# Convolution taps of the second channel group moved up by one to three units in an eight-core hybrid decoder layer

**Profiler page.** The page is one execution under the profiler, slowest core; times in us unless marked ns, Lnnn a source line. Parts: engine busy times, 40 slices in busy tenths (PEclk is TensorE's granted clock), DMA queues, the critical chain, the costliest instruction groups (busy, mean ns, idle before and its releaser), DMA issues.

```text
span 320.1 us, 4359 instructions; the slowest of 8 cores (315.6 to 320.1 us)
## 1 busy us (share of the span) xinstructions
PE 296.4 (93%) x1700; PEld 200.8 (63%) x1700; DVE 165.4 (52%) x199; ACT 131.9 (41%) x208; POOL 119.1 (37%) x93
## 2 busy tenths in 40 slices
PE   0689999999999989999979999999999999999991
PEld 0566666654677656656457767777835888888331
DVE  0799967637942810798368324357477412210202
ACT  1634422126107348712644567562436643432102
POOL 5799998500353336794023612268000000000010
PEclk9999999999999999999979999999999999999996
DMA  5998857888277464666899957869699999999922
GB/s 89 360 294 310 272 200 262 284 239 266 74 256 262 80 195 187 201 199 199 283 294 349 303 137 205 278 214 328 206 297 269 361 334 307 316 336 330 335 101 66
DMA packets 23539, 79.04 MB, mean 247 GB/s; under 512 B 2784, under 2 KB 2912, under 8 KB 23520
## 3 DMA queue, kind: packets, MB, share of 16 engines
q1 hardware_dynamic: 22768, 77.34, 75.4%
q10 hardware_dynamic: 752, 1.43, 2.1%
HBM read 78.24 MB, written 0.52 MB: 246 GB/s over the span
## 4 chain that ended last, share of the span: by engine, by line
PE 84%; DVE 8%; DMA 3%; ACT 2%; issue 1%; SPq 0%; ACTq 0%
PE bank L414 14%; PE bank L416 12%; PE bank L415 12%; PE bank L446 12%; PE bank L693 9%; PE bank L682 5%; PE bank L556 4%; PE bank L595 3%; PE bank L596 3%; PE bank L593 3%; DMA raw_ring<-in_x 3%; PE bank L568 2%; DVE xT_lo L1141 2%; DVE w_hl_ring L1149 1%; PE bank L490 1%; DVE h_own L1272 1%
## 5 line engine op out<-in xcount | busy, mean ns | idle before, releaser
L414 PE MATMUL bank<-xT_hi,w_hl_ring 128*128 128x512 f32 x128 | 52.0, 406 | 13.0 <-DVE w_hl_ring L1167 11.1
L415 PE MATMUL bank<-xT_lo,w_hl_ring 128*128 128x512 f32 x128 | 50.5, 394 | 0.0
L416 PE MATMUL bank<-xT_hi,w_hl_ring 128*128 128x512 f32 x128 | 50.4, 394 | 0.0
L1055 POOL TENSOR_TENSOR u_hl<-u,u_hl 128x512 fp32r<-128x512 f32 x8 | 16.7, 2090 | 68.8 <-ACT u_hl L739 68.8
L414 PEld LDWEIGHTS bank<-xT_hi,w_hl_ring 128*128 128x128 f32 x128 | 24.4, 191 | 26.4 <-DVE w_hl_ring L1167 11.1
L446 PE MATMUL bank<-raw_ring,own_g 128*64 128x512 f32 x164 | 40.1, 601 | 0.0
L1149 DVE TENSOR_TENSOR w_hl_ring<-raw_ring,w_hl_ring 128x1024 fp32r<-128x1024 f32 x15 | 25.0, 1664 | 23.4 <-ACT w_hl_ring L739 23.4
L1119 POOL TENSOR_TENSOR y<-y,gain_out 128x512 f32<-128x512 f32 x1 | 1.3, 1272 | 83.5 <-ACT junk L739 83.5
L1296 DVE TENSOR_TENSOR qk_lo<-bank,qk_hi 128x512 fp32r<-128x512 f32 x16 | 11.0, 690 | 34.4 <-ACT qk_hi L739 34.4
L416 PEld LDWEIGHTS bank<-xT_hi,w_hl_ring 128*128 128x128 f32 x128 | 24.3, 190 | 5.3
L415 PEld LDWEIGHTS bank<-xT_lo,w_hl_ring 128*128 128x128 f32 x128 | 24.5, 191 | 4.7
(11 more groups left out here) (199 smaller groups left out, 556.2 us busy)
## 6 DMA issues: line engine op xcount, KB each, us to landing
raw_ring<-in_Q SPq DMA_DIRECT2D x16, 512.0 KB, 6.8
raw_ring<-in_ZL SPq DMA_DIRECT2D x16, 512.0 KB, 6.2
raw_ring<-in_KT SPq DMA_DIRECT2D x11, 512.0 KB, 6.5
raw_ring<-in_ZA SPq DMA_DIRECT2D x9, 512.0 KB, 8.4
raw_ring<-in_XB SPq DMA_DIRECT2D x8, 512.0 KB, 5.8
raw_ring<-in_OL SPq DMA_DIRECT2D x8, 512.0 KB, 6.4
raw_ring<-in_OA SPq DMA_DIRECT2D x8, 512.0 KB, 19.2
raw_ring<-in_x SPq DMA_DIRECT2D x7, 512.0 KB, 7.7
```

What stands on the lines that cost most here:

```text
L414: nc.tensor.matmul(dst, a_hi, b_hi, start=start, stop=False)
L415: nc.tensor.matmul(dst, a_hi, b_lo, start=False, stop=False)
L416: return nc.tensor.matmul(dst, a_lo, b_hi, start=False, stop=stop)
```

**Starting point.**

| | us |
|---|---|
| median of 3 runs | 321.43 (321.35 to 322.22) |
| the profiled execution | 321.81 |
| its span (core 5, the slowest) | 320.1 |
| spans of the eight cores | 315.6 to 320.1 |
| TensorE busy | 296.4 (93%) |
| VectorE busy | 165.4 (52%) |
| ScalarE busy | 131.9 (41%) |
| GpSimd busy | 119.1 (37%) |

**Task.**

```python
h = rmsnorm(x, norm_g)
q, k, v, f_logit, z_attn, x_lru, z_lru = split(h @ w_in)
attn = forgetting_attention(q, k, v, log_sigmoid(f_logit + b_f))
attn = rmsnorm(attn, attn_norm_g) * silu(z_attn)
u = causal_depthwise_conv(x_lru, conv_w, conv_b)      # y[t] = sum_k w[k] x[t-3+k] + b, width 4
r = sigmoid(u @ w_r + b_r); i = sigmoid(u @ w_i + b_i) # one 128x128 block per channel block
a = exp(-8 * r * softplus(-lam))
h_t = a_t * h_{t-1} + sqrt(1 - a_t**2) * i_t * u_t     # scan over the 512 tokens
lru = rmsnorm(h_t, lru_norm_g) * silu(z_lru)
out = rmsnorm(x + concat(attn, lru) @ w_out, final_norm_g)
```

**Change tried.** Three things move, and no instruction is added or left out.

- The taps of the second channel group are no longer tied to `KT` 0, 1, 2 and `ZA` 1, 2, 3, but to a table: those of groups 4 and 5 at `ZL` 14, `ZL` 15, `KT` 0, those of 6 and 7 at `KT` 2, `ZA` 1, `ZA` 2.
- On ScalarE `begin_u(6)` and `begin_u(7)` go from `ZA` 0 to `KT` 0, `u_hi(4)` with the table's Sigmoid from `ZA` 1 to `ZA` 0; on GpSimd `u_lo(4)` from `ZA` 1 to `ZA` 0.
- The turn of the second key slice, `turn_keys(1)`, goes behind `own_step("ZA", 1, 4)` on TensorE, and its two parts, `qk_hi_part(1)` and `qk_lo_part(1)`, from `KT` 2 to `ZA` 1.

```diff
+        TAPS_B = {("ZL", 14): ((4, 5), (1,)), ("ZL", 15): ((4, 5), (2,)), ("KT", 0): ((4, 5), (3,)),
+                  ("KT", 2): ((6, 7), (1,)), ("ZA", 1): ((6, 7), (2,)), ("ZA", 2): ((6, 7), (3,))}
...
             turn_keys(0)
             keys(2)
+            own_step("ZA", 1, 4)
             turn_keys(1)
-            own_step("ZA", 1, 4)
             keys(3)
...
-                if (kind, i) == ("KT", 2):
+                if (kind, i) == ("ZA", 1):
                     qk_hi_part(1)
...
-                if (kind, i) == ("ZA", 0):
+                if (kind, i) == ("KT", 0):
                     begin_u(6)
                     begin_u(7)
-                if (kind, i) == ("ZA", 1):
+                if (kind, i) == ("ZA", 0):
                     u_hi(GROUP)
 
                     activate(rstd_y[:], ones[:, 0:1], ACT.Sigmoid)
...
-                if (kind, i) == ("ZA", 1):
+                if (kind, i) == ("ZA", 0):
                     u_lo(GROUP)
...
-                if (kind, i) == ("KT", 2):
+                if (kind, i) == ("ZA", 1):
                     qk_lo_part(1)
...
-                if kind == "KT" and i < CONV_W - 1:
-                    convolve((4, 5), (i + 1,))
-                if kind == "ZA" and 1 <= i < CONV_W:
-                    convolve((6, 7), (i,))
+                if (kind, i) in TAPS_B:
+                    convolve(*TAPS_B[kind, i])
```

**Predicted.** The prediction took TensorE's waits as the bound, chiefly 2.29 us ahead of gates_b(4) and the clock fall behind it. Gains of 2.20 + 1.52 = 3.7 us took 321.4 to 317.7 us, 8-in-10 range 316.9 to 319.3.

**After the run.** Change in run time: -1.1%.

The changed kernel takes 318.0 us (median), against 321.43 before: ratio 0.9892, 95% interval 0.9852 to 0.9931. Two more series of it gave 318.41 beside 321.48 (0.9908, 0.9894 to 0.9923) and 317.91 beside 321.57 (0.9897, 0.9874 to 0.9921). So it is 3.1 to 3.7 us faster; 317.7 was forecast. One of the first six executions took 363.6 us, with the granted clock of four cores at 0.82 to 0.85; such executions come with the kernel before too (365.6 and 367.4 us), and ratios and comparisons leave them out (the median of the other five is 317.8).

A forecast was written before the change was run, and what follows sets the result against it.

The forecast's parts named there:

- What bounded the kernel: TensorE's chain of waits; where the change works, chiefly 2.29 us idle ahead of gates_b(4), with group 4's third tap late.
- The gap, 2.20 forecast: At gates_b(4): start moves from 163.12 to 160.92, gaining 2.20 us; bounds some 1.2 to 2.9.
- ScalarE's sum: ScalarE's queue added up from turn_keys(0) at 156.0 through the key copies to the gate at 160.9 us.
- The 0.7 us by which `turn_keys(0)` was to move: begin_u(6) and begin_u(7) ahead of key unit 1's copy delay turn_keys(0) by 0.7 us; bounds nothing to 1.5.
- I named the copies as what ends last ahead of the gate: At gates_b(4): key unit 3's copy done at 160.8, the gate 0.10 behind; TensorE's gap at most 0.2 us.
- The clock, 1.52 forecast: Behind gates_b(4): without the long wait no clock fall on the slowest core, gaining 1.52 us; bounds 0 and 1.52.
- Next to be late, `pick_h(0)`: VectorE's pick ahead of gate 4's Sigmoid and qk_hi(2): 0.1 to 0.2 us to spare, nothing counted.
- The table load: On ScalarE ahead of key unit 2's copy: 1.28 us, copy 1.41 behind its start; the skill's sum would gain only 0.8.
- The sum, 3.7 us: Whole kernel, slowest core: 2.20 + 1.52 = 3.7 us, taken from the median 321.4 to give 317.7 us.
- 305.3 everywhere: Sign expected after the change: every core's span, less its wait for the first operands, comes to 305.3 us.
- Rivals: Four alternatives: clock fall stays, 319.2 (0.09); wait handed on, 318.7 (0.05); gain absorbed, 321.4 (0.02); slower, 322.9 (0.02).
- Rival 2: Wait handed on: begin_u costs its whole 1.5, or late pick_h(0) delays turn_keys(3); price 1 us, 318.7 us, chance 0.05.

The follow-up runs named there:

- Experiment 3: Kernel before, with only VectorE's taps of groups 4 and 5 moved up to ZL 14, ZL 15, KT 0; 318.71 us, ratio 0.9905.
- experiment 1: Kernel before, with nine unread matmuls filling TensorE's wait ahead of gates_b(4); 320.24 us, ratio 0.9961.
- (2): Changed kernel, with TensorE made to wait for pick_h(0) ahead of gates_b(4); 321.45 us, ratio 0.9997.
- experiment 4: Changed kernel, with turn_keys(1), qk_hi_part(1) and qk_lo_part(1) back in their former places; 319.07 us, ratio 0.9913.

**Why the prediction was right.**

- **What bounded the kernel:** one wait at `gates_b(4)`, for the late third tap. Experiment 3 moves only that, and 1.53 of 2.26 us come.
- **The gap, 2.20 forecast:** 2.26 on every core. From `turn_keys(0)` to the gate ScalarE's sum gave 4.92 us, and 4.92 it is. The 0.7 us by which `turn_keys(0)` was to move came as 0.64 (1.62 us behind `ZA` 0 for 0.98), with a wait of 0.57. One step missed by a hair: I named the copies as what ends last ahead of the gate. The gate starts 0.96 us behind the `ZA` step, as the fillers of experiment 1 do, which wait for nothing; so TensorE's own work sets it now, 0.13 us behind the last copy's end.
- **The clock, 1.52 forecast:** right for cores that fell, as filling the wait (1) and putting it back (2) show. That a wait of this size brings the fall on one core and not on another is seen, not explained. Of 16 profiled cores of the kernel before 11 fell, none of 24 of the changed kernel in this stage.
- **Next to be late, `pick_h(0)`:** in the changed kernel it isn't (ScalarE idles 0.29 us ahead of `qk_hi(2)`, 0.1 to 0.2 were forecast); 1.3 us later, in experiment 4, it is.
- **The table load:** the row of 1.28 us carried the sum. The Trainium skill's drain of some 1380 ns behind it ("ScalarE: Activation LUTs", "What ACT_TABLE_LOAD costs") doesn't show: after the change, too, the next copy starts 158.78 - 157.37 = 1.41 us behind the load's start, the tiny Sigmoid included.
- **The sum, 3.7 us:** 3.4, 3.1 and 3.7 in three series. The term that was a little too large is the step from one core to the slowest of eight. I took the whole fall off the slowest core and nothing else into account. Over all executions compared the mean core went from 317.9 to 314.9, so by 3.0 us. About two thirds of the cores had fallen (11 of 16 in the profiles, 66% by their mean clocks), and 2.26 + 1.52 x 0.66 is 3.3; early waits take a part of it back, as the 24 profiled cores of the changed kernel average 305.5 us less first wait, for 305.1 where nothing disturbs. The slowest core tends to be one that fell, so it can gain more than the mean, but the latest core to start hasn't always fallen, and now and then an early wait, on any core, sets the new maximum. "305.3 everywhere" was 305.0 to 305.5 on twenty of 24, 306.0 on one and 307.6 to 308.3 on three.
- **Rivals:** none came. Rival 2 had the right place for its wait: `begin_u` at full price would have been 1.5, it was 0.57 and bought more than it cost.

**What to carry to other kernels.**

Look for the one late instruction behind a long wait, not for the engine the profile names: a copy was named here, and it was late because a tap stood behind two `qk_lo` in VectorE's order while that engine idled for 3.5 us. Price a wait twice, by its length and by the clock behind it, and read the second price by comparing cores of one run, some of which fell. Once an engine's waits are gone, compare cores by span less first wait: that shows half a microsecond that the time of the slowest of eight hides.

**What the runs showed that was not expected.**

- The same wait of 2.3 us brings the lower clock on some cores and not on others: five and six of eight in two profiles, two of eight after 2.37 us. Three early waits of 2.00 to 2.43 us all brought it. After 0.77 us none of eight cores fell, after 1.30 us none of seven.
- Matmuls whose result nobody reads, put into a wait, made the kernel 1.3 us faster.
- A matmul chain that reaches its weights half a microsecond earlier meets a transfer that takes 9.7 us on one core of eight, and 5.9 to 8.1 on the others: 1.09 us of wait, more than the version gained. The margin of 1 us that the forecast named was thin.
- An early wait of 2.0 to 2.4 us behind a late transfer came in three of 24 profiled cores of the changed kernel, in code that is the same before and after.
